# Recurrent blocks of a hybrid mixer layer: roots, first scan and modulation products moved into block 0, and squares first in the prelude

**Profiler page.** How to read it: one execution, slowest core, us unless ns; L and a number is a source line. 1 busy time by engine, 2 the same in 40 slices (tenths; PEclk the granted TensorE clock), 3 DMA queues, 4 the chain that set the end, 5 groups by cost and what they waited for, 6 DMA issues and landing times.

```text
span 1323.6 us, 17514 instructions; the slowest of 8 cores (1318.0 to 1323.6 us)
## 1 busy us (share of the span) xinstructions
PE 1184.9 (90%) x5554; PEld 549.3 (41%) x5634; DVE 1001.9 (76%) x787; ACT 680.0 (51%) x883; POOL 231.3 (17%) x370
## 2 busy tenths in 40 slices
PE   6779979898888877889997886999989999999997
PEld 1454434343343332334543442455534444444443
DVE  0579999658899987735554998898899899999322
ACT  1562233778899988113654575554544444443111
POOL 0141222000000000201112332221121222322000
PEclk9799989999999988889998997999989999999999
DMA  9947324544344342983434437698377776675231
GB/s 288 287 118 180 88 56 120 122 114 131 108 124 116 84 112 80 185 205 96 164 123 88 116 84 145 95 145 145 58 119 116 119 125 116 115 127 107 65 116 75
DMA packets 68264, 164.69 MB, mean 124 GB/s; under 512 B 13760, under 2 KB 15184, under 8 KB 66128
## 3 DMA queue, kind: packets, MB, share of 16 engines
q0 software_dynamic: 32288, 66.60, 33.2%
q1 hardware_dynamic: 28976, 95.40, 21.2%
q10 hardware_dynamic: 6912, 1.58, 0.6%
HBM read 166.42 MB, written 34.35 MB: 152 GB/s over the span
## 4 chain that ended last, share of the span: by engine, by line
PE 62%; DVE 15%; ACT 10%; issue 6%; DMA 5%; POOL 0%; SPq 0%; ACTq 0%; DVEq 0%; another core or an unknown queue 0%; POOLq 0%
PE psum L809 12%; PE psum L775 12%; PE psum L790 12%; PE psum L475 6%; DVE arena L1315 4%; DVE arena L1318 4%; DMA arena<-t1S 3%; PE psum L757 3%; PE psum L649 2%; PE psum L511 2%; PE psum L629 2%; PE psum L747 2%; ACT arena L1133 2%; PE psum L801 2%; PE psum L638 2%
## 5 line engine op out<-in xcount | busy, mean ns | idle before, releaser
L1461 DVE SCALAR_TENSOR_TENSOR arena<-arena 128x1024 f32<-128x1024 f32 x328 | 401.0, 1280 | 27.3 <-ACT arena L1180 12.7
L475 PE MATMUL psum<-arena 128*128 128x512 bf16 x1001 | 234.9, 385 | 8.8 <-ACT arena L1047 7.2
L790 PE MATMUL psum<-arena 128*128 128x512 bf16 x768 | 177.7, 386 | 7.3 <-DVE arena L1474 7.3
L775 PE MATMUL psum<-arena 128*128 128x512 bf16 x768 | 177.4, 385 | 2.7 <-ACT arena L1156 2.7
L809 PE MATMUL psum<-arena 128*128 128x512 bf16 x745 | 164.7, 379 | 1.9 <-DVE arena L1484 0.7
L475 PEld LDWEIGHTS psum<-arena 128*128 128x128 bf16 x1024 | 100.2, 99 | 129.4 <-issue 21.1
L775 PEld LDWEIGHTS psum<-arena 128*128 128x128 bf16 x768 | 75.9, 100 | 95.4 <-issue 10.9
L790 PEld LDWEIGHTS psum<-arena 128*128 128x128 bf16 x768 | 74.4, 99 | 96.9 <-issue 14.4
L809 PEld LDWEIGHTS psum<-arena 128*128 128x128 bf16 x768 | 75.1, 98 | 91.4 <-issue 1.0
L1153 ACT ACTIVATE arena<-psum 128x1024 f32<-128x1024 f32 x48 | 49.1, 1023 | 87.3 <-PE psum L775 68.2
L1024 ACT ACTIVATE arena<-psum,arena 128x1024 f32<-128x1024 f32 (+1 forms) x96 | 78.4, 917 | 6.3 <-PE psum L475 2.1
(11 more groups left out here) (137 smaller groups left out, 1682.8 us busy)
## 6 DMA issues: line engine op xcount, KB each, us to landing
arena<-wup POOLq DMA_DIRECT2D x96, 256.0 KB, 6.4
arena<-xtok SPq DMA_DIRECT2D x32, 512.0 KB, 18.3
arena<-wmod SPq DMA_DIRECT2D x24, 512.0 KB, 12.7
arena<-arena POOLq DMA_DIRECT2D x24, 512.0 KB, 5.5
arena<-win POOLq DMA_DIRECT2D x40, 256.0 KB, 5.1
gelS<-arena SPq DMA_DIRECT2D x8, 1024.0 KB, 7.2
arena<-wmodt SPq DMA_DIRECT2D x16, 512.0 KB, 4.9
arena<-gelS SPq DMA_DIRECT2D x8, 1024.0 KB, 5.0
```

The source lines that it names most:

```text
L475: i = e.matmul(out, wt[:, k * 128:(k + 1) * 128], src[:, k, :], start=k == 0, stop=k == 7)
L775: m = e.matmul(rows(out, 128), wgb[u % 3][:, k * 128:(k + 1) * 128], hf4[:, t0 + 4 * p:t0 + 4 * p + 4, k, :], start=k == 0, stop=k == 7)
L790: m = e.matmul(rows(out, 128), wub[u % 3][:, k * 128:(k + 1) * 128], hf4[:, t0 + 4 * p:t0 + 4 * p + 4, k, :], start=k == 0, stop=k == 7)
L1461: e.scalar_tensor_tensor(out=rows(sums_of(u), 64), in0=gp3s[u % 3][:, dy:dy + 16, dx:dx + 64], scalar=V("ffn_conv_w", t * 24 + j), in1=row ...
```

**Timings so far.**

- time, median of 3 runs: 1322.19 us (1322.14 to 1322.54)
- the profiled execution's own time: 1325.2 us
- its span, slowest core (4): 1323.6 us
- spans of the cores: 1318.0 to 1323.6 us
- PE busy: 1184.9 us (90%)
- DVE busy: 1001.9 us (76%)
- ACT busy: 680.0 us (51%)
- POOL busy: 231.3 us (17%)
- chain that ended last: PE 62%, DVE 15%, ACT 10%, issue 6%, DMA 5%

**Computes.**

```python
def rglru_coeffs(xc, w_a, b_a, w_x, b_x, lam):      # 8 blocks of 128 channels
    r = sigmoid(einsum('blnc,ncd->blnd', xb, w_a) + b_a)
    i = sigmoid(einsum('blnc,ncd->blnd', xb, w_x) + b_x)
    log_a = -LRU_C * r * softplus(-lam)
    a = exp(log_a)
    return a, sqrt(-expm1(2.0 * log_a)) * i * xc    # then h = scan(a, b), both directions
...
def reference(...):
    sh1_x, sc1_x, ga1_x, sh2_x, sc2_x, ga2_x = split(silu(c) @ w_mod + b_mod, 6)   # and the same of c_ctx
    hc = rmsnorm(ctx, g_pre_mix) * (1.0 + sc1_c) + sh1_c
    hx = rmsnorm(x, g_pre_mix) * (1.0 + sc1_x) + sh1_x
    # z = h @ w_in -> u_pool, u_lru, u_gate, g_pool, g_lru; xc = conv1d(u_lru), 4 taps
    # context scans start from zero, latent scans from the context's final states
    y_pool = pool_mixer(u_pool)                      # box means over 2x2 .. 16x16, minus identity, @ pool_w
    y_lru = (h_f + h_b) * gelu(u_gate)
    m = sigmoid(g_pool) * (y_pool @ w_proj_pool) + sigmoid(g_lru) * (y_lru @ w_proj_lru)
    x = x + ga1_x * rmsnorm(m @ w_out, g_post_mix)
    f = conv_ffn(rmsnorm(x, g_pre_ffn) * (1.0 + sc2_x) + sh2_x)     # 3x3 depthwise conv, gelu gate
    return x + ga2_x * rmsnorm(f, g_post_ffn)
```

**Modification.**

- Prelude: ACT squares tokens 0 to 3 before it copies row 3 of the modulation (before, two of them came behind it). The counts `cn1` are loaded early, and DVE takes their reciprocal before it scales the first group.
- Pool stage: PE's projection `zg 5` comes before `pool_mix(2)`, and ACT's `gel_in(5)` before `pool_out(2)`.
- Recurrent block 0: ACT takes both roots before `sig1(0, 1)`. DVE makes ten products in block 0 (24 to 33) where it made five; `scaled_in(0, 0)` and `scan0(0)` come between `sums(0, 0)` and `sums(0, 1)`, and `scaled_in(0, 1)` between `sums(0, 1)` and `sums(0, 2)`. Blocks 1 to 5 make 2, 1, 1, 1 and 1 products where they made 3, 2, 2, 2 and 2.
- SyncE's order of weight rows follows the products, and the load of `gel` for block 0 moves ahead.

```diff
--- before.py
+++ after.py
@@ -288,7 +288,7 @@
 
 
         NCH = (4, 5)
-        COND = [list(range(24, 29)), [29, 30, 31], [32, 33], [34, 35], [36, 37], [38, 39], [], []]
+        COND = [list(range(24, 34)), [34, 35], [36], [37], [38], [39], [], []]
 
         MIXAT = {0: 0, 1: 1, 3: 2, 4: 3, 6: 4, 7: 5, 9: 6, 10: 7, 11: 8, 13: 9}
         TRAT = {m + 3: i for m, i in MIXAT.items() if m < 13}
@@ -593,8 +593,8 @@
             project_pool("u", 4, R4)
             project_pool("zg", 4, R4)
             project_pool("u", 5, R4)
+            project_pool("zg", 5, R4)
             pool_mix(2)
-            project_pool("zg", 5, R4)
             project_pool("u", 6, R4)
             project_pool("zg", 7, R4)
             project_pool("u", 7, R4)
@@ -948,11 +948,9 @@
 
             for q in range(3):
                 row_in(q)
-            square(0)
-            square(1)
+            for t in range(4):
+                square(t)
             row_in(3)
-            square(2)
-            square(3)
             for g in range(3):
                 for t in range(4 * g + 4, 4 * g + 8):
                     square(t)
@@ -979,8 +977,8 @@
             pool_in(4)
             gel_in(4)
             pool_in(5)
+            gel_in(5)
             pool_out(2)
-            gel_in(5)
             pool_in(6)
             gel_in(7)
             pool_in(7)
@@ -1063,6 +1061,8 @@
             sig1(0, 0)
             squared(0, 0)
             squared(0, 1)
+            rooted(0, 0)
+            rooted(0, 1)
             sig1(0, 1)
             for n in N8:
                 if n:
@@ -1082,8 +1082,9 @@
                 sig1(n, 2)
                 if n < 7:
                     conved(n + 1)
-                rooted(n, 0)
-                rooted(n, 1)
+                if n:
+                    rooted(n, 0)
+                    rooted(n, 1)
                 if n < 6:
                     padded(n + 2)
             sig1(7, 3)
@@ -1267,9 +1268,9 @@
             e.tensor_scalar(out=hbias, in0=V("lru_ba", 0, 32), scalar1=0.5, scalar2=None, op0=ALU.mult).then_inc(*s_der.tick("hs1"))
             e.wait_ge(*s_lam[1])
             e.tensor_scalar(out=hs1, in0=lsp, scalar1=-4.0, scalar2=None, op0=ALU.mult).then_inc(*s_der.tick("hb"))
-            normed(0)
             e.wait_ge(*d_cn1[0])
             e.reciprocal(out=cn1, in_=cn1).then_inc(*s_cn1.tick(0))
+            normed(0)
             e.wait_ge(pe_done, full["cols", 3])
             e.tensor_tensor(out=modx[:, 0:16], in0=ps[6][:, 0:32:2], in1=V("b_mod", 0, 16), op=ALU.add).then_inc(*s_der.tick("bx"))
             e.tensor_tensor(out=modc, in0=ps[6][:, 1:32:2], in1=V("b_mod", 0, 16), op=ALU.add).then_inc(*s_der.tick("bc"))
@@ -1383,15 +1384,26 @@
                 modulate(0, j)
             for n in N8:
                 sums(n, 0)
+                if n == 0:
+                    modulate(0, 5)
+                    modulate(0, 6)
+                    scaled_in(0, 0)
+                    scan0(0)
+                    modulate(0, 7)
                 if n:
                     both(n - 1)
                     pregate(n, 0)
                 sums(n, 1)
+                if n == 0:
+                    modulate(0, 8)
+                    scaled_in(0, 1)
                 if n:
                     gated(n - 1)
                     pregate(n, 1)
                     modulate(n, 0)
                 sums(n, 2)
+                if n == 0:
+                    modulate(0, 9)
                 if n == 6:
                     e.wait_ge(*s_cond.last)
                     e.wait_ge(*s_modA[5])
@@ -1408,10 +1420,9 @@
                 if n < 6:
                     diag(e, n + 2)
                 if n:
-                    modulate(n, 2)
-                scaled_in(n, 0)
-                scan0(n)
-                scaled_in(n, 1)
+                    scaled_in(n, 0)
+                    scan0(n)
+                    scaled_in(n, 1)
                 sums(n, 3)
                 scan1(n)
             both(7)
@@ -1756,6 +1767,7 @@
             e.dma_start(out=cond, in_=cc[:, :]).then_inc(*d_cc.tick(0))
             e.dma_start(out=ident, in_=ident_d[:, :]).then_inc(*d_ident.tick(0))
             e.dma_start(out=vecs, in_=vecs_d[:, :]).then_inc(*d_vecs.tick(0))
+            e.dma_start(out=cn1, in_=cnt_d[0:1, :].partition_broadcast(128)).then_inc(*d_cn1.tick(0))
 
             def load_wm(i):
                 e.dma_start(out=wmb[i], in_=wmod[i]).then_inc(*d_wm[i // 2].tick(i))
@@ -1770,9 +1782,7 @@
                 load_wm(i)
             for i in range(8, 16):
                 load_wm(i)
-            load_xa(0)
-            e.dma_start(out=cn1, in_=cnt_d[0:1, :].partition_broadcast(128)).then_inc(*d_cn1.tick(0))
-            for g in range(1, 5):
+            for g in range(5):
                 load_xa(g)
             e.dma_start(out=sx, in_=crow.partition_broadcast(128)).then_inc(*d_crow.tick(0))
 
@@ -1822,9 +1832,11 @@
                 e.wait_ge(*s_t1[n, t])
                 e.dma_start(out=t1S[n, t], in_=t1w[t % 2]).then_inc(*d_t1S[t % 2].tick((n, t)))
 
-            for i in COND[0]:
-                load_wm2(i + 2)
+            load_wm2(26)
+            load_wm2(27)
             load_gel(0)
+            for i in (28, 29, 30):
+                load_wm2(i)
             for n in N8:
                 for t in R4:
                     if n and t == 2:
@@ -1834,6 +1846,9 @@
                             if i + 2 < 40:
                                 load_wm2(i + 2)
                     store_t1(n, t)
+                    if n == 0:
+                        for i in ((31, 32), (33, 34), (35,), ())[t]:
+                            load_wm2(i)
                 if n == 7:
                     e.wait_ge(*s_gt[0])
                     e.dma_start(out=ggS[0].rearrange("(c p) -> c p", p=128), in_=gt[0:8]).then_inc(*d_ggS.tick(0))
```

**Estimate beforehand.** Each touched stage was taken as bound by something else: DVE in prelude and pool stage, PE behind a late `sums` in block 0. Sum -4.0 + 4.7 - 2.8 = -2.1 us; expected 1319.9 us, between 1316.2 and 1324.0.

**Outcome.** Run time stayed within half a per cent, up by 0.36%.

The changed kernel takes 1328.1 us (median; the kernel before 1322.19 us). The ratio of its time to that of the kernel before is 1.0036, 95% interval 1.0022 to 1.0049: it is slower by some 4.8 us. Its profiled execution has a span of 1326.8 us on the slowest core (core 5; spans of 1321.2 to 1326.8 us), where the kernel before had 1323.6 us (core 4; 1318.0 to 1323.6 us).

The account below looks back on a forecast made before the run.

Parts of the forecast that it names:

- The swapped projection: Pool stage: the moved projection lies off DVE's chain, so it was said to change nothing.
- The prelude: Before the pool stage: group 0 is modulated before group 1's norm is ready at 52.16 us, winning about 4 us.
- Block 0: Recurrent block 0: the early scan delays the second `sums`, then PE's merge, zu(2) and the last `sums`; 4.7 us lost.
- Waits for weight rows: Strongest way to a slower kernel: they grow block 0's slip to 7 us, about 1325.5 us; slower had chance 0.15.
- Block 1: Recurrent block 1: losing its third product, which waited 2.59 us for weights, wins 2.8 us.
- Blocks 2 to 5: Recurrent blocks 2 to 5: one product less in each wins nothing, since ACT and PE set the pace.

**Why the forecast of a small gain was wrong.**

Forecast were 1319.9 us, between 1316.2 and 1324.0; the kernel became slower, ratio 1.0036 (1.0022 to 1.0049), about 4.8 us. The main cause is block 0: with the roots, the scan and the products put forward, PE waits there for ACT and DVE, and the block grows from 31.4 to 38.2 us (mean of the cores). The swapped projection costs 2.3 us more. Together these 9.1 us outweigh the 4.4 us that the prelude wins. The forecast's sum was -2.1 us; of the 6.9 us between it and the measured +4.8, the projection has 2.3 us, block 0 2.1 us and block 1 1.4 us; the rest lies in the small terms of the sum below. Built up part by part, the time goes from 0.9954 of the kernel before (prelude alone) over 0.9984 (with the swapped projection), 1.0004 (with the early roots) and 1.0022 (with the early scan) to 1.0036 (with the ten products).

- **The prelude: right in cause, with some luck in the size.** Forecast were 4.0 us, since DVE's modulation of group 0, not the norm of group 1, set the start of the next group. The pool stage starts 4.4 us earlier (mean of the cores), and DVE carries that through its 157.0 us unchanged. Alone this part makes the kernel faster by 0.46%. DVE's first scaling starts 2.5 us earlier, and this row, the reciprocal of the kernel before on core 4, no longer stands between scaling and modulation:

```profile
49.54 2.54 DVE L1272 RECIPROCAL arena<-arena 128x384 f32<-128x384 f32 x1
```

  The 4.0 us took for granted that the modulation would end before the norm and that the norm would be no earlier. The norm came 1.2 us earlier (52.9 to 51.7 us, mean), and on six of the eight cores the modulation ended after it and still set the start; the two errors cancel.
- **The swapped projection: this step failed.** It was called free, because the projection lies off DVE's chain. But the mix that follows the pool stage's sixth channel block is on the chain, and it ran at full clock only where PE was busy right up to it. The mix in the kernel before (core 4) and in the changed kernel (core 5), with PE's wait ahead of it (the first row has a record of 15 of the 16 matmuls):

```profile
219.16 3.61 PE L552 MATMUL psum<-arena 128*128 128x512 bf16 x15 [0.45 <-DVE arena L1328]
```

```profile
216.50 5.09 PE L552 MATMUL psum<-arena 128*128 128x512 bf16 x16 [7.11 <-DVE arena L1329]
```

  With the projection moved on top of the prelude alone, PE stood still for 7.11 us, the granted clock was 0.52 of 2.4 GHz in the 6 us in which the mix began, and the mix took 5.78 us; on the same core with the prelude alone it took 3.61 us at 1.00. From the end of the pool stage to block 0 the swap cost 2.4 us there and 2.3 us in the changed kernel. PE's long wait was there before as well, 7.42 us ahead of the mix before this one, where it cost nothing on that core; the projection then filled the time between the two mixes. The Trainium skill, "TensorE: Matmul & The Clock Gate", section "Wait — 56ns, not 53.3ns?" in Part 1, gives the starts of back-to-back matmuls with 512 columns as 215.7 ns apart at 2.4 GHz and 426.7 ns at 1.2 GHz. The traces agree: from the first matmul of the mix to PE's next step, zu(0), the 16 matmuls take 3.45 us with the prelude alone, 216 ns each, and 5.61 us with the swap, 351 ns each, a mixture of the two levels.
- **Block 0: the mechanism was right, the size was not.** Forecast were 4.7 us, by way of a late second `sums` that holds PE's merge, zu(2) and the gates of block 1. Measured are 6.8 us (mean of the cores). The way from the first to the second `sums` grew as forecast, by 8.0 us (7.4 to 15.4; forecast 7.7). The mis-sized term is what follows. By the forecast 3.0 of these 7.7 us would be absorbed between the second and the fourth `sums`, in PE's gaps and in the time that the fourth stood ready before DVE came to it; only 1.3 us were (18.3 to 17.0 us, mean). The forecast ran PE's merge and zu(2) at full clock, but behind its waits PE had lost the clock again. The merge that waited for the second `sums`, and zu(2) behind it, on core 0 and on core 3:

```profile
283.63 3.57 PE L649 MATMUL psum<-arena 128*128 128x512 bf16 x8 [3.15 <-DVE arena L1347]
287.00 9.17 PE L618 MATMUL psum<-arena 128*128 128x512 bf16 x40
```

```profile
280.99 1.89 PE L649 MATMUL psum<-arena 128*128 128x512 bf16 x8 [2.37 <-DVE arena L1347]
282.79 7.94 PE L618 MATMUL psum<-arena 128*128 128x512 bf16 x40
```

  Core 3 is the only one on which both kept their full speed. There the second to the fourth `sums` took 15.3 us and block 0 36.2 us, 4.8 us more than before, where 4.7 were forecast. On the other seven the merge took 3.19 to 3.57 us, and block 0 37.5 to 40.2 us. On core 0 the stretches of the changed kernel read (PEclk is the granted clock as a share of full speed):

```profile
core 0: us, PE busy (x) PEld busy (x) DVE busy (x) ACT busy (x) POOL busy (x), PEclk, DMA share, GB/s
...
268.00:274.00 6.00, 5.78 (x29) 2.61 (x27) 1.36 (x3) 5.97 (x4) 0.00 (x0) 1.00 0.78 244
274.00:284.00 10.00, 3.94 (x9) 1.19 (x10) 9.90 (x8) 3.16 (x4) 0.00 (x0) 0.59 0.15 53
284.00:296.00 12.00, 12.00 (x49) 5.22 (x47) 7.03 (x11) 4.19 (x6) 0.00 (x0) 0.77 0.50 175
```

  In the 10 us around the second `sums` PE is busy for 3.94 us and its granted clock is 0.59; in the next 12 us, busy throughout, it is still 0.77, where the kernel before had 1.00 in both.
- **What in block 0 does it.** The roots put forward, without scan and products, made block 0 2.5 us longer: two roots and two table loads stand ahead of the tanh that frees PE's bank. The scan put forward added another 2.5 us, and the products 1.8 us. A table load took 1.28 us each time. The Trainium skill, "ScalarE: Activation LUTs", section "What ACT_TABLE_LOAD costs", has about 1283 ns for it. The traces agree. Waits for weight rows, named with 7 us in block 0 as the way to a slower kernel, were a smaller part: the size came out, the cause did not. On core 5 DVE waited 3.72 and 3.25 us for rows; but with the scan put forward and no extra products DVE waited 5.74 us for the first root instead. On cores 0 and 4 the second of these waits was 4.6 and 4.7 us, longer than the root needed, and there the second `sums` came 16.3 us after the first instead of 15.1 to 15.2 on the others: the rows cost 1.2 us on two cores of eight.
- **Block 1: half the size.** Forecast were 2.8 us, from a wait of 2.59 us for weights in the trace of the slowest core. Measured are 1.4 us (mean), for two reasons. That wait was not there on all cores: six had 2.3 to 3.1 us, cores 0 and 2 only 0.5. DVE's timeline of core 0, kernel before, has the same product as

```profile
316.72 1.23 DVE L1374 SCALAR_TENSOR_TENSOR arena<-arena 128x1024 f32<-128x1024 f32 x1 [0.49 <-DMA arena<-wmodt]
```

  And the block did not become as short as the removed wait and product would allow. It had taken 34.7 us on cores 0 and 2 and 36.8 to 38.1 on the others; in the changed kernel all eight take 35.4 us. So core 4 won 2.2 us, and cores 0 and 2 lost 0.7. Where the product stood, the scan's input now waits for ACT's root (core 5):

```profile
322.87 2.56 DVE L1340 TENSOR_TENSOR arena<-arena 128x2304 f32<-128x2304 f32 x1 [1.23 <-ACT arena L1039]
```

  On core 0 the second `sums` of the block, too, now waits 1.60 us for ACT, where it waited 0.47 us before.
- **Blocks 2 to 5: right.** One product less in each was called worth nothing. Block 2 went from 34.5 to 34.3 us, blocks 3 to 7 together from 165.7 to 166.2.

Sum, in the order of the stages: -4.4 (prelude) + 2.3 (swap) + 6.8 (block 0) - 1.4 (block 1) - 0.2 (block 2) + 0.5 (blocks 3 to 7) + 1.2 (behind them) = +4.8 us at the end of DVE's stream. Blocks 3 to 5 lose a product each; behind them the change does nothing. Between the partial kernels of the build-up the stretch behind the blocks varies from 776.6 to 778.9 us without order; what makes it vary is not settled.

**What to carry to other kernels.**

Work that fills an engine's wait is not free to move because it lies off the chain: ask what the engine does just before its next step on the chain, and whether TensorE then still has its clock. Before an instruction is put into a gap of one in-order stream, look for the small step behind it (here a 0.7 us `sums` and a 0.6 us tanh) that another engine needs to go on. Take the price of a wait from all cores, not from the slowest one alone.

**Not expected of the hardware.**

A wait that by itself delayed nothing was dear. With the projection moved forward PE stood still for 7.11 us on every core, until DVE's data came as before, and the next 16 matmuls took 5.08 to 5.95 us on the eight cores instead of 3.61.

A shorter wait had no fixed price. In block 0 of the changed kernel PE waits 3.13 or 3.14 us for ACT's tanh on every core, and the eight matmuls behind that wait took 1.89 us on four cores and 3.09 to 3.57 us on the other four; no run shows what decides it. On core 3 it was these eight (3.16 us) that were slow, which only shortened PE's next wait (2.37 us). On cores 1, 5, 6 and 7 it was the merge behind the next wait (3.19 to 3.40 us), which is on the chain, and on cores 0, 2 and 4 both. On core 0 zu(2) took 9.17 us instead of 7.94, though it stands behind the merge that was waited for and follows it without a gap.
